# The first two output-projection tiles in two halves, and stick-breaking values produced turned

### What does this kernel compute?

```python
# layer 0                                             # compressed/selected/window, and sliding window with sinks
return jnp.concatenate([o_a, o_b], axis=-1) @ w_out
# layer 1                                             # block attention, and stick-breaking attention
o = jnp.einsum('bhqk,bkhd->bqhd', w.astype(dt), v)    # stick-breaking values
return jnp.concatenate([o_c, o_d], axis=-1) @ w_out
# layers 2 and 3                                      # dilated attention, normed, and gated linear attention
mixed = jnp.concatenate([a_out, g_out], axis=-1)
return mixed @ w_out
# behind each mixer, and so for each feed-forward part
x = x + gate * rms_norm(y, norm_w)
```

### Which lines change?

The first two output tiles are taken together, chunk by chunk, into two banks (`out_first`); their first four chunks are taken during the mixer (behind the attention steps in the hybrid layers), the other four when the second half of O is there. In `mixer_ab` the fill runs two pieces a step from step 18 on, and four chunks are turned in it. In `mixer_cd` the stick-breaking values are multiplied so that they come out feature by row, without the copy to O and without transposes. Tiles 2 and 3 follow as before. ScalarE's loop above is not touched; VectorE's differs in the banks that it reads.

```diff
+STICK_OUT = (0, 2, 1, 3)
+OUT_BANK = ((2, 3, 0, 1), (2, 7, 0, 4), (2, 3, 0, 1), (2, 3, 0, 1))
...
+        def stick_out(c):
+
+            return banks[(1, 3)[c // 2]][:, 256 * (c % 2):256 * (c % 2) + 256]
...
+        def quicker(gen, after):
+
+            for n in itertools.count():
+                next(gen, None)
+                if n >= after:
+                    next(gen, None)
+                yield
```

TensorE:

```diff
-            def out_proj(s, m, ks=range(KC)):
-                for t in range(4):
+            def out_first(s, m, ks):
+
+                two = []
+                for t in range(2):
                     k, h, l = split_tile("T")
-                    b = t % 4
+                    b = OUT_BANK[m][t]
                     claim(b)
                     q.wait_ge(s_lo, k + 1)
-                    parts = [(128, 1024 * c, banks[b][:, 256 * c:256 * c + 256]) for c in range(2)]
-                    if t == 0:
-                        blocks2_first(parts, h, l, lambda kc: (s_ol, 8 * m + list(ks).index(kc) + 1), ks)
-                    else:
-                        blocks2(parts, h, l)
+                    rel[b] = [(s_y, 8 * s + 2 * t + 2)]
+                    two.append((b, h, l))
+                for n, kc in enumerate(ks):
+                    q.wait_ge(s_ol, 8 * m + n + 1)
+                    for b, h, l in two:
+                        for c in range(2):
+                            a = slice(1024 * c + kc * 128, 1024 * c + kc * 128 + 128)
+                            t = mm3(banks[b][:, 256 * c:256 * c + 256], h[:, a], l[:, a], HH[:, kc, :], HL[:, kc, :],
+                                    n == 0 and c == 0, n == KC - 1)
+                            if n == KC - 1:
+                                t.then_inc(s_grp, 1)
+                    yield
+
+            def out_proj(s, m):
+                for t in (2, 3):
+                    k, h, l = split_tile("T")
+                    b = OUT_BANK[m][t]
+                    claim(b)
+                    q.wait_ge(s_lo, k + 1)
+                    blocks2([(128, 1024 * c, banks[b][:, 256 * c:256 * c + 256]) for c in range(2)], h, l)
                     rel[b] = [(s_y, 8 * s + 2 * t + 2)]
                 stat_sum(2 * s + 1)
```

TensorE, mixer_ab:

```diff
                     yield from compressed()
+                    yield from transposed(0, range(4), (2, 3))
+                    for _ in range(4):
+                        next(early)
+                        yield
 
+                early = out_first(s, 0, range(KC))
                 f = fill()
-                weave(attend(ab_steps(), 0), f)
+                weave(attend(ab_steps(), 0), quicker(f, 18))
                 drain(f)
-                drain(transposed(0))
+                drain(transposed(0, range(4, 8), (4, 5, 6, 7), 4), early)
                 out_proj(s, 0)
```

TensorE, mixer_cd:

```diff
-                    if h == 0:
-                        claim(1)
-                        claim(3)
-                    mm(banks[1][:, hs], w[:, 0:128], v[0])
-                    mm(banks[3][:, hs], w[:, 128:256], v[0], stop=False)
-                    mm(banks[3][:, hs], w[:, 256:384], v[1], start=False).then_inc(s_sv, 1)
-                    rel[1], rel[3] = [(s_ob, 1)], [(s_ob, 2)]
+                    if h % 4 == 0:
+                        claim(b)
+                        rel[b] = [(s_ol, 8 + 7 + h // 4)]
+                    mm(banks[b][r:r + 64, c0:c0 + 256], v[0], w[:, 0:256], stop=False)
+                    mm(banks[b][r:r + 64, c0 + 128:c0 + 256], v[1], w[:, 256:384], start=False).then_inc(s_sv, 1)
...
                     yield from proj_M(1, CD_M[2:], 2, (2,))
+                    yield from transposed(1, range(4), (2, 7))
+                    for _ in range(4):
+                        next(early)
+                        yield
 
+                early = out_first(s, 1, (0, 1, 2, 3) + tuple(4 + c for c in STICK_OUT))
                 f = fill()
                 weave(stick(), twice(f))
-                drain(f)
-                drain(transposed(1))
+                drain(f, early)
                 out_proj(s, 1)
```

TensorE, hybrid:

```diff
-                drain(transposed(m, range(4), n0=4))
-                out_proj(s, m, (4, 5, 6, 7, 0, 1, 2, 3))
+                early = out_first(s, m, (4, 5, 6, 7, 0, 1, 2, 3))
+                for _ in range(4):
+                    next(early)
+                drain(transposed(m, range(4), (4, 5, 6, 1), 4), early)
+                out_proj(s, m)
```

ScalarE, mixer_cd (the same generators of fill on ScalarE and VectorE are left out here):

```diff
-                drain(transposed(1))
+                q.wait_ge(s_sv, 8)
+                for n, c in enumerate(STICK_OUT):
+                    if n >= 2:
+                        q.wait_ge(s_ol, 8 + 4 + n - 1)
+                    copy(HH[:, 4 + c, :], stick_out(c)).then_inc(s_oh, 1)
                 out_proj(s)
```

VectorE, mixer_cd:

```diff
-                for qt in range(2):
-                    q.wait_ge(s_sv, 8)
-                    e.tensor_copy(O[:, qt, 512:1024], banks[1 + 2 * qt][:, :]).then_inc(s_ob, 1)
-                drain(transposed(1))
-                out_proj(s)
+                for n, c in enumerate(STICK_OUT):
+                    q.wait_ge(s_oh, 8 + 4 + n + 1)
+                    tt(HL[:, 4 + c, :], stick_out(c), HH[:, 4 + c, :].bitcast(F), ALU.subtract).then_inc(s_ol, 1)
+                out_proj(s, 1)
```

More of the change, by code:

```diff
@@ L1 @@
+import itertools
 import math
@@ L518, in o_ready @@
                 return ((s_oa, 2), (s_on, 8), (s_oa, 4), (s_oa, 6))[m]
-            return ((s_on, 6), (s_ob, 2), (s_ob, 4), (s_ob, 6))[m]
+            return ((s_on, 6), None, (s_ob, 2), (s_ob, 4))[m]
+        def stick_out(c):
+            return banks[(1, 3)[c // 2]][:, 256 * (c % 2):256 * (c % 2) + 256]
         def drain(*gens):
@@ L892, in fourth @@
                     v = [cd.VD[:, kt, 64 * h:64 * h + 64] for kt in range(2)]
-                    hs = slice(64 * h, 64 * h + 64)
+                    r, b, c0 = 64 * (h % 2), (1, 3)[h // 4], 256 * (h // 2 % 2)
                     q.wait_ge(s_zw, h + 1)
                     q.wait_ge(s_take, TAKEN[1, "M", 1 if h < 4 else 2, 1])
-                    if h == 0:
-                        claim(1)
-                        claim(3)
-                    mm(banks[1][:, hs], w[:, 0:128], v[0])
-                    mm(banks[3][:, hs], w[:, 128:256], v[0], stop=False)
-                    mm(banks[3][:, hs], w[:, 256:384], v[1], start=False).then_inc(s_sv, 1)
-                    rel[1], rel[3] = [(s_ob, 1)], [(s_ob, 2)]
+                    if h % 4 == 0:
[3 more added lines that the diff above has]
+                    mm(banks[b][r:r + 64, c0 + 128:c0 + 256], v[1], w[:, 256:384], start=False).then_inc(s_sv, 1)
                 def stick():
@@ L1148, in transposed @@
                     src = banks[ring[n % len(ring)]][:, 0:S]
-                    q.wait_ge(s_tr, 8 * m + n0 + n + 1)
+                    q.wait_ge(s_tr, (0, 8, 12, 20)[m] + n0 + n + 1)
                     if scale_of is None:
@@ L1241, in mixer_ab @@
                 f = fill()
-                weave(attend(ab_steps(), 0, after), f)
+                weave(attend(ab_steps(), 0, after), quicker(f, 18))
                 drain(f)
-                drain(transposed(0))
+                drain(transposed(0, range(4, 8), (4, 5, 6, 7), 4))
                 out_proj(0)
@@ L1411, in hybrid @@
                 drain(f, g)
-                drain(transposed(m, range(4), n0=4, scale_of=out_norm))
+                drain(transposed(m, range(4), (4, 5, 6, 1), 4, out_norm))
                 out_proj(s)
@@ L1639, in proj_M, with out_proj @@
                     yield
-            def out_proj(s):
+            def out_proj(s, m):
                 for t in range(4):
@@ L1645, in out_proj @@
                     for c in range(2):
-                        e.tensor_copy(Y[:, 2 * t + c, :], banks[t % 4][:, 256 * c:256 * c + 256]).then_inc(s_y, 1)
+                        o = banks[OUT_BANK[m][t]][:, 256 * c:256 * c + 256]
+                        e.tensor_copy(Y[:, 2 * t + c, :], o).then_inc(s_y, 1)
                     for c in range(2):
@@ L1905, in mixer_ab @@
                 at.hold = False
-                weave(attend(ab_steps(), 0, after), with_side(f))
+                weave(attend(ab_steps(), 0, after), with_side(quicker(f, 18)))
                 at.hold = False
                 drain(f)
-                drain(transposed(0))
-                out_proj(s)
+                drain(transposed(0, range(4, 8), (4, 5, 6, 7), 4))
+                out_proj(s, 0)
             def mixer_cd(s):
```

### What did one profiled run look like?

The page is one execution under the profiler, slowest core; times in us unless marked ns, Lnnn a source line. Parts: engine busy times, 40 slices in busy tenths (PEclk is TensorE's granted clock), DMA queues, the critical chain, the costliest instruction groups (busy, mean ns, idle before and its releaser), DMA issues.

```text
span 1523.1 us, 24863 instructions
## 1 busy us (share of the span) xinstructions
PE 1364.2 (90%) x10452; PEld 1299.0 (85%) x10452; DVE 966.8 (63%) x1640; ACT 658.7 (43%) x1062; POOL 23.0 (2%) x48
## 2 busy tenths in 40 slices
PE   2899789999988787999988988999998998899996
PEld 0788688999968787999978878899996887899996
DVE  5667967886567566766466476566556556566654
ACT  1334345444354444444344354544444444444442
POOL 0000000000000000000000000000000000000000
PEclk9977699999989999999999798999999989999999
DMA  9836436767536543543534223354453322245451
GB/s 385 280 121 252 167 111 228 270 253 253 207 147 221 187 145 112 193 179 147 199 132 149 100 94 111 118 187 177 166 199 139 125 83 85 110 166 194 150 185 53
DMA packets 41196, 258.24 MB, mean 170 GB/s; under 512 B 4587, under 2 KB 6795, under 8 KB 16508
## 3 DMA queue, kind: packets, MB, share of 16 engines
q1 hardware_dynamic: 34320, 211.53, 38.4%
q0 software_dynamic: 5856, 42.21, 7.5%
q10 hardware_dynamic: 908, 2.91, 0.5%
HBM read 255.29 MB, written 1.08 MB: 168 GB/s over the span
## 4 chain that ended last, share of the span: by engine, by line
PE 74%; DVE 14%; ACT 7%; issue 3%; DMA 2%; SPq 0%; DVEq 0%; ACTq 0%
PE bank L558 22%; PE bank L559 21%; PE bank L560 21%; PE bank L563 8%; DVE t L1459 7%; ACT t L1036 3%; DVE t L1462 3%; DMA t<-wall 2%; DVE t L1489 2%; PE bank L766 1%; DVE t L1721 1%; ACT t L1045 1%; PE bank L736 1%; ACT t L1169 1%; DVE t L1736 1%
## 5 line engine op out<-in xcount | busy, mean ns | idle before, releaser
L558 PE MATMUL bank<-t 128*128 128x256 f32 (+1 forms) x3056 | 884.1, 289 | 51.2 <-DVE t L1462 29.8
L560 PE MATMUL bank<-t 128*128 128x256 f32 (+1 forms) x3056 | 872.3, 285 | 0.0
L559 PE MATMUL bank<-t 128*128 128x256 f32 (+1 forms) x3056 | 871.7, 285 | 0.0
L1459 DVE TENSOR_TENSOR t<-t 128x256 f32<-128x256 f32 (+7 forms) x583 | 579.1, 1006 | 231.2 <-ACT t L1036 181.8
L558 PEld LDWEIGHTS bank<-t 128*128 128x128 f32 x3056 | 588.1, 192 | 62.9 <-issue 46.7
L559 PEld LDWEIGHTS bank<-t 128*128 128x128 f32 x3056 | 588.9, 193 | 1.3
L560 PEld LDWEIGHTS bank<-t 128*128 128x128 f32 x3056 | 587.7, 192 | 0.3
L1036 ACT ACTIVATE t<-t 128x2048 fp32r<-128x2048 f32 (+3 forms) x213 | 364.5, 1713 | 51.7 <-PE bank L560 46.5
L563 PE MATMUL bank<-t 128*128 128x256 f32 (+10 forms) x1058 | 208.3, 371 | 75.5 <-DMA t<-consts 24.5
L563 PEld LDWEIGHTS bank<-t 128*128 128x128 f32 (+4 forms) x1058 | 149.7, 221 | 108.9 <-issue 34.4
L1459 DVE TENSOR_TENSOR t<-bank,t 128x256 f32<-128x256 f32 (+6 forms) x234 | 101.5, 441 | 146.2 <-PE bank L560 100.8
(11 more groups left out here) (82 smaller groups left out, 275.2 us busy)
## 6 DMA issues: line engine op xcount, KB each, us to landing
t<-wall SPq DMA_DIRECT2D x150, 1024.0 KB, 4.9
t<-wall SPq DMA_DIRECT2D x64, 704.0 KB, 4.0
t<-wall POOLq DMA_DIRECT2D x40, 1024.0 KB, 5.9
t<-wall SPq DMA_DIRECT2D x6, 512.0 KB, 3.6
t<-scratch SPq DMA_DIRECT2D x1, 2048.0 KB, 9.3
t<-wall SPq DMA_DIRECT2D x2, 576.0 KB, 3.6
t<-xin ACTq DMA_DIRECT2D x1, 1024.0 KB, 9.8
out<-t SPq DMA_DIRECT2D x1, 1024.0 KB, 3.9
```

The costliest lines, as they stand in the source:

```text
L558: e.matmul(out, lh, rh, start=first, stop=False, skip_group_check=True)
L559: e.matmul(out, lh, rl, start=False, stop=False, skip_group_check=True)
L560: return e.matmul(out, ll, rh, start=False, stop=last, skip_group_check=True)
L1459: return e.tensor_tensor(out, a, b, op)
```

### How fast was the old version?

| | |
|---|---|
| median of 3 runs | 1529.73 us (1529.0 to 1529.96) |
| profiled execution | 1524.88 us, span 1523.1 us |
| TensorE busy | 1364.2 us (90%), granted clock 0.937 |
| VectorE, ScalarE busy | 966.8 us (63%), 658.7 us (43%) |
| chain that ended last | PE 74%, DVE 14%, ACT 7% |

### What happened to the run time?

Run time went up by 1.1%.

The changed kernel takes 1545.22 us (median of 4 runs, 1543.17 to 1546.46), the kernel before 1529.37 us beside it: ratio 1.0113, 95% interval 1.0094 to 1.0132, slower by some 16 us. The profiled execution took 1543.17 us, its span is 1541.4 us. TensorE is busy for 1371.4 us (1364.2 before), VectorE for 964.8, ScalarE for 657.7: the work is nearly the same, the waits are not. In the chain that ended last ScalarE went from 7% to 9% and TensorE from 74% to 70%.

The account below looks back on a forecast made before the run. It took the serial chain of splits, low parts, Y copies and squares (5.7 us a tile) as the bound. Gains of 0.8 us per hybrid layer, 1.2 and 0.3 us elsewhere made about 3 us: 1526.5 us, range 1517 to 1531.

Parts of the forecast that it names:

- about 1 us earlier in the hybrid layers: End of the first output tile in a hybrid layer: about 923.0 us before, about 922 after, a win of some 0.8 us.
- The chain behind the first tile: Output projection: split, low part, two Y copies and squares pace each tile; three rounds, 18.7 us, lie before the closing sum.
- a round of 5.7 us: One output tile's split (1.91 us), low part (2.29 us), copies and square with handovers, against 5.6 us of matmuls.
- the 22 us that the moved matmuls weigh: Gain by the matmuls alone: 5 to 6 us in each mixer, about 22 us in all.
- the start of the early half: Hybrid mixer's end: 48 early matmuls start at 909.7 us, where TensorE stood idle, and end at 915.3 at full clock.
- 1.2 us of gain: Stick-breaking (second) mixer: wins about 1.2 us, as its end still waits for a side weight's DMA.
- 2 to 3 us as the price: Slower case, first two mixers: half-clock early matmuls hold up attention and stick chains by 2 to 3 us; 1533 us, chance 0.10.
- The wait for a side weight's DMA: End of the stick-breaking mixer: this wait was to remain after the change, leaving a win of about 1.2 us.
- 0.3 us of gain: First mixer: wins about 0.3 us, since VectorE fills its end.

### Why was the prediction wrong?

The change was forecast to win about 3 us, by 1526.5 us; it cost 16 us, at 1545.22 us against 1529.37 us (ratio 1.0113).

**The main cause.** At the end of each mixer three rounds follow the first finished output tile: ScalarE splits a weight tile (1.9 us), VectorE takes its low part (2.29 us), copies a tile to Y, ScalarE squares it and only then starts the next split. A round takes 5.25 us, and the change neither shortens nor overlaps it, so the sum of squares that closes the mixer moves with the first tile. The forecast had that tile end about 1 us earlier in the hybrid layers; the change made it later everywhere, by 2.6 to 3.3 us in three mixers and by 9.8 us in the second. It finishes the second output tile together with the first, which the rounds cannot use. TensorE then is done early for nothing: it waits 5.0 us ahead of the closing sum (1.4 before), and does that sum at half clock, 2.09 us in place of 1.14. By the two profiles the second mixer lost 9.4 us, the first 2.9, the hybrid layers 2.3 each.

Two runs show that the rounds and the first tile decide. With the weight splits in two of the three rounds cut to half (half of those tiles' columns stay unsplit), the changed kernel took 1528.96 us, level with the kernel before (ratio 1.0009), while the same cut moved the kernel before by nothing (1527.76 against 1527.52 us). With only the first tile in halves, the kernel took 1525.73 us and was slightly faster than before (ratio 0.9990, 0.9980 to 0.9999): the first tile was 10.8 us behind the attention's last values in the hybrid layers (13.5 before the change), and the closing sum started some 4 us earlier in each of them, against 0.7 and 4.7 us later in the first two mixers.

The Trainium skill's page "Perfetto Trace Analysis" (section Optimization Strategies) says that when the matmul engine idles for others, those engines on the critical path are the ones to work on; the trace agrees, with 5.0 us of such idling in each mixer and 16 us back when their work there was cut.

**The chain behind the first tile: right after the change, wrong before it.** The prediction made a round of 5.7 us the limit, of splits, low parts, copies and squares, and so denied the 22 us that the moved matmuls weigh. That held, with the round 0.45 us too long: it measured 5.25 us, as the squares start while the copies still run. But the prediction took the chain for the limit before the change too. There the copies came every 5.70 us and each waited 0.36 us for TensorE; with half splits VectorE just waited 2.29 us and nothing moved. TensorE had set the pace, with 0.45 us a round to spare. So the change did win 1.35 us behind the first tile in each mixer, which the forecast did not have, and lost more ahead of it.

**The hybrid layers: the step that failed is the start of the early half.** It was to start as the attention's last values are done, so that the first tile would end at 922 us, 12.3 us behind them. It started 2.16 us later, because the second tile's bank still held the last turned chunk, whose low part VectorE takes behind the first rows' output scaling; and behind that idle stretch the clock had fallen, so that 48 matmuls took 7.5 us instead of 5.6. The first tile's copy came 16.2 us behind the last values (13.5 before). With banks that were free the early half started at once and at full clock, the copy came after 12.4 us, as forecast, and the kernel took 1539.38 us. That removed about a third of the loss; in these layers the closing sum then started 2.5 us earlier than before the change, so the rest of the loss lay in the first two mixers.

**The second mixer: the sign was wrong, and here most was lost.** The prediction gave it 1.2 us of gain and named 2 to 3 us as the price if the early pieces, at half clock, held up the steps. They did, and the first tile came 9.8 us later. (The wait for a side weight's DMA, by which the forecast limited the gain, was 2.41 us before and does not appear in the changed kernel.) The four turned chunks go from TensorE to ScalarE to VectorE, and VectorE's 1.2 us of modulation work and the next scores stand behind them in its order; TensorE waited 2.25 us, its granted clock was 0.55 over 18 us, and steps of 3.8 us took 7.7 and 10.6 us. With the modulation work put ahead of the pieces the waits were 1.2 us again, the two steps took 4.6 and 7.1 us in the traced run, and the kernel took 1538.74 us (1532.97 to 1542.39). With the pieces taken out of the steps it took 1537.64 us. The runs of one kernel differ by up to 12 us here, so the price is known only roughly.

**The first mixer.** 0.3 us of gain was forecast; its first tile came 3.3 us later and its closing sum 1.9 us. The steps are busier near the end, as the trace suggests, with the attention's last values at 187.0 us in place of 177.3; no run isolated it, so the cause stays open there.

**What was left out of the sum.** The closing sum at half clock, 0.95 us in each of four mixers: the forecast took the closing sum's start from the rounds, but not that TensorE would come to it slow, out of a longer wait. The Trainium skill's page "TensorE: Matmul & The Clock Gate" (section What's actually happening) puts it so: "the default state is throttled, and activity releases the throttle." The trace agrees: behind the 5.0 us of waiting the sum ran at half speed, 2.09 us, and behind 1.4 us of waiting at full speed, 1.14 us.

### What carries over to other kernels?

Work moved off the busiest engine pays only until the next chain takes over, so put the two periods side by side first: here 5.70 us a tile of matmuls against 5.25 us of serial splits, 0.45 us a round of room, whatever the 48 moved matmuls weigh. When a serial chain hangs on the first result, finish that one first: one tile in halves was 1.2% faster than two, by the ratios (1.0113 and 0.9990). Two tiles side by side cost the first one 1.6 us even in free banks, and in the banks as chosen another 3.8 us in each hybrid layer, as they needed one that was still held. Filler put into a step is priced by its hand-overs, its place in the other engines' order and the buffer it must find free, not only by its busy time.

### What did the runs show of the hardware?

Short waits can go with a low clock: in the stick steps of the changed kernel, TensorE's waits of 0.75, 2.25 and 1.52 us between bursts came with a granted clock of 0.55 over 18 us; with waits of 0.75, 1.2 and 1.2 us the same bursts ran at 1.00 in the traced run with the modulation work put first. The same 256-column matmul started each 0.21 us at half clock and each 0.12 us at the full one.

The spread of one program goes with the clock: of 25 runs of the kernel before, the shortest took 1523.59 us at a mean granted clock of 0.943, the longest 1530.83 us at 0.935. One trace of such a kernel shows one case of where TensorE slows down: the kernel with the second mixer's pieces put behind the steps took from 1533.34 to 1545.04 us in four runs.
